# A hybrid attention and MoE layer on one core: expert weights through ten 2 MB buffers instead of five of 4 MB, router loads issued later, one wait dropped

## The chip, the cores and the metric

One core of a Trainium2 chip runs the whole program. Five engines matter: TensorE (PE, with PEld for its weight loads), VectorE (DVE), ScalarE (ACT), GpSimd (POOL) and SyncE (SP), whose queue issues every DMA here; the core's 16 DMA engines move the data. The metric is device microseconds (us) of one execution. MB is 10^6 bytes and MiB is 2^20 in what follows; the GB/s of the profile are 10^9 bytes per second.

## The reference, cut to what matters

One layer on 256 tokens of width 2048, in float32: an input projection, three attention branches (MoBA, NSA, GLA) whose outputs are gated and merged, the output projection `w_out`, a residual, and a mixture of 32 experts of which every token takes 2. Only the expert part reads much memory:

```python
def expert_block(args):
    toks, e = args
    xb = ht[toks]
    return (jax.nn.silu(xb @ w_gate[e]) * (xb @ w_up[e])) @ w_down[e]
...
y = jax.ops.segment_sum(y_rows * row_w[:, None], row_tok, num_segments=T)
return rmsnorm(x + y, final_norm_g)
```

`w_gate` and `w_up` are 2048 x 512 for each expert, `w_down` is 512 x 2048, each 4 MiB; 32 experts hold 384 MiB (402.65 MB), and the kernel reads all of it once.

## The kernel before

**Ahead of the experts.** Weights of the projections and of `w_out` come in units of 1 MiB. SP loads unit u into one of three `raw` buffers; ACT copies it to its high part `whi` (L1181), DVE subtracts to get the low part `wlo` (L1481) and adds 1 to `s_lo`; PE then runs 24 matmuls on it (eight triples, L629 to L631) and adds 1 to `s_use`. ACT may write `whi` of unit u only when `s_use` is at least u-2, so when unit u-3 is done. SP issues the load of unit u when `s_lo` has reached u-2. The last 16 units, from `U_WO` on, are `w_out`: four column groups g of four units qd (L947 to L973). Between the first and the second of them PE transposes the last piece of the merged branches (`turn_merged`, L826), for which DVE must have merged it (L1530, L1532), and DVE does that only after the `wlo` of the second `w_out` unit.

SP's program around the first `w_out` units (L480 to L502): the loop index i is the unit's number in `w_out`. At i = 0 it waits for `s_use` to reach `U_WO` (every earlier unit computed) and issues five loads for the router (`rw`, `g2r`, `rbb`), whose buffers are free from then on. At i = 2 it has the same wait for the reload of x, at i = 3 it loads `g2b`. From i = 6 on single experts of the first buffers of expert weights follow the `w_out` loads, and 14 more MiB as the attention's buffers come free. PE reads `g2r` after unit 1 (L966), DVE scales `rw` by it (L1711), and the router's logits of the first group need that (L934).

**The experts.** They are taken four at a time (`QUAD`), in 8 quads. A quad is 12 bays of 4 MiB: 8 of gate and up by turns (4 kk x 2) and 4 of down. A bay holds for each of the four experts [128 partitions x 2048 floats], one DMA of 1 MiB each, in runs of 8 KB (L478). Bays go through a ring of `NSLOT` = 5 buffers, 20 MiB in all. SP waits on `s_bay` before it refills a buffer (L528), PE waits on `s_land` of the buffer (L1020) and adds 1 to `s_bay` after the bay's matmuls (L1036, L1085). Four experts of 32 slots each stand side by side on PE's columns, so a bay is 16 matmuls of 32 x 512 (32 records in the trace).

**The end.** In the last quad the four down bays are cut by output columns instead: bay c holds 512 columns of all rows (L470), in runs of 2 KB, so that PE can finish column block c (`down_last`), scatter it to the tokens (L1105), and ACT and DVE can add it, square it and multiply by the final gain (L1835, L1392, L1813) while the next block is coming. The last of them is waited for in four parts of 1 MiB (`s_tail`). Then come the final norm (L1854, L1858) and four output DMAs of 512 KiB in runs of 4 KB (L549).

PE also waits for `s_route` twice: at L993, before it reads the number of passes, and again at L1032 after its first expert bay.

Of the kernel before, what the change touches and what calls it, by code (L numbers as in the profile page):

```python
# [35 lines left out]
GU_BAYS, DN_BAYS = 8, FT  # L36
BAYS = GU_BAYS + DN_BAYS
NBAY = NQ * BAYS
NSLOT = 5
LAST_SLOT = (NBAY - 1) % NSLOT  # L40
SLOT_USES = [(NBAY - i + NSLOT - 1) // NSLOT for i in range(NSLOT)]
SLOT_USES[LAST_SLOT] -= 1
Y_SLOT = (NBAY - DN_BAYS - 1) % NSLOT
# [128 lines left out]
def build(nc, x, norm1_g, w_in, cmp_pe, cmp_w1, cmp_w2, gla_wa, gla_ba, gla_norm_g, w_br_moba, w_br_nsa,  # L172
          w_br_gla, w_out, norm2_g, rg_w, rg_b, re_w, re_b, e_gate, e_up, e_down, final_g, out):
    SCHED = schedule()
    with ExitStack() as ctx:
# [151 lines left out]
        UN = QUAD * USIZE  # L327
        REGION = (4, 2, 1, 0, 3)
# [62 lines left out]
        def _(sp):  # L391
# [70 lines left out]
            def load_bay_part(b, e):  # L462
# [3 lines left out]
                if n == NQ - 1 and i >= GU_BAYS:  # L466

                    j, c = e, i - GU_BAYS
                    quad, cols = slice(QUAD * n, QUAD * n + QUAD), slice(c * W, c * W + W)
                    sp.dma_start(bay[slot][:, j].rearrange("p (e n) -> p e n", e=QUAD),  # L470
                                 down_v[quad, j, :, cols].rearrange("e p n -> p e n")
                                 ).then_inc(s_tail[j] if c == DN_BAYS - 1 else s_land[slot], 16)
                    return
                if i < GU_BAYS:
                    src = (gate_v, up_v)[i % 2][ex, i // 2]
                else:
                    src = down_v[ex, i - GU_BAYS]
                sp.dma_start(bay[slot][:, e], src).then_inc(s_land[slot], 16)  # L478

            for i in range(4 * N_WG):  # L480
# [11 lines left out]
                if 6 <= i < 10:  # L492
                    load_bay_part(0, i - 6)
                if i in (11, 12):
                    load_bay_part(1, i - 9)
                if i == 0:
                    sp.wait_ge(s_use, U_WO)
# [10 lines left out]
            load_bay_part(*raw_part[load_of(U_END - 3) % 3])  # L508
            sp.wait_ge(s_lo, U_END - 1)
            load_bay_part(*raw_part[load_of(U_END - 2) % 3])  # L510
            sp.wait_ge(s_use, U_END - 2)
            load_bay_part(*lo_part[(U_END - 3) % 3])
            load_bay_part(*hi_part[(U_END - 3) % 3])
            sp.wait_ge(s_lo, U_END)
            load_bay_part(*raw_part[load_of(U_END - 1) % 3])
            sp.wait_ge(s_use, U_END - 1)
            load_bay_part(*lo_part[(U_END - 2) % 3])
            load_bay_part(*hi_part[(U_END - 2) % 3])
            sp.wait_ge(s_use, U_END)
            load_bay_part(*lo_part[(U_END - 1) % 3])  # L520
            sp.wait_ge(s_hg, TT * N_WG)
            load_bay_part(1, 1)
            load_bay_part(*hi_part[(U_END - 1) % 3])
            for e in range(QUAD):
                load_bay_part(4, e)
# [81 lines left out]
        def _(pe):  # L607
# [339 lines left out]
            for g in range(N_WG):  # L947
                banks = [(TT * g + t) % 4 for t in range(TT)]
                for qd in range(4):
# [14 lines left out]
                    if g == 0 and qd == 1:  # L964
# [58 lines left out]
            def gate_up(q, n, kk):  # L1023
# [27 lines left out]
            def down_last(q, c, j0=0, j1=FT):  # L1051

                n = NQ - 1
                if c == 0:
                    pe.wait_ge(s_hm, q * NQ + (n + 1))
                if c < DN_BAYS - 1:
                    w = landed(q, BAYS * n + GU_BAYS + c)
                else:
                    w = bay[LAST_SLOT]
                for j in range(j0, j1):  # L1060
                    if c == DN_BAYS - 1:
                        pe.wait_ge(s_tail[j], 16 * q + 16)
                    for e in range(QUAD):
                        last = mm(ps[SLOTS * e:SLOTS * e + SLOTS, 2 + c, :], hmid[:, j, SLOTS * e:SLOTS * e + SLOTS],
                                  w[:, j, e * W:e * W + W], start=j == 0, stop=j == FT - 1)
                if j1 == FT:
                    last.then_inc(s_bay, 1)
# [819 lines left out]
```

## Time and profile before

| | us |
|---|---|
| median of 3 runs (1967.09 to 1976.06) | 1968.24 |
| the profiled execution | 1974.26 |
| its span from first to last instruction | 1972.2 |
| outside of the span | 2.1 |
| PE busy | 1612.6 (82%) |
| DVE busy | 609.4 (31%) |
| ACT busy | 496.3 (25%) |
| DMA moved | 580.08 MB |

The busy PE is made of pipelined matmuls whose ends are modelled, so 82% is not PE at its peak. The row of slices on the page divides the span in 40 parts of 49.3 us each: the projections and the attention fill the first 18, `w_out` and the router the next 3, the experts the rest. In the chain of work that ended last PE has 55%, DMA 25% and SP's queue 17%.

### The profile page before, as it was taken

The numbers are of one execution on the slowest core, as the hardware profiler recorded it, in microseconds if no ns is written. First come the engines' busy times: TensorE is split into PE (matmuls) and PEld (weight loads), VectorE is DVE, ScalarE is ACT, GpSimd is POOL, SyncE is SP. The second block draws the span as 40 slices with busy tenths as digits, with TensorE's granted clock in tenths as the row PEclk, the third lists the DMA queues.
The fourth block names the chain that finished last, engine by engine and source line by source line (L and its number), as shares of the span: only waits on it lengthen the run. The fifth ranks groups of instructions, "written<-read, shape, count | busy, mean of one in ns | idle before, by whom it ended". The sixth has DMA issues, their size and how long they took to land.

```text
span 1972.2 us, 22042 instructions
## 1 busy us (share of the span) xinstructions
PE 1612.6 (82%) x9449; PEld 1064.8 (54%) x9449; DVE 609.4 (31%) x781; ACT 496.3 (25%) x594; POOL 9.4 (0%) x42
## 2 busy tenths in 40 slices
PE   7999999989999999997998656666675765756656
PEld 7999988878888888886873112121131211212111
DVE  4443566545555554553541100101010010100102
ACT  5333443345454433333430000000000000000001
POOL 1000000000000000000000000000000000000000
PEclk9999999999999999998999878888687777887887
DMA  7555554464335555556879999999999999999997
GB/s 233 187 191 185 167 172 160 129 213 148 124 123 172 193 190 193 183 189 215 293 309 410 422 421 421 421 421 421 421 421 421 421 421 421 421 421 421 421 390 258
DMA packets 179048, 580.08 MB, mean 294 GB/s; under 512 B 17560, under 2 KB 63100, under 8 KB 131216
## 3 DMA queue, kind: packets, MB, share of 16 engines
q1 hardware_dynamic: 178960, 578.80, 76.5%
q8 instruction: 68, 1.11, 0.2%
q14 instruction: 20, 0.16, 0.0%
HBM read 576.66 MB, written 2.10 MB: 293 GB/s over the span
## 4 chain that ended last, share of the span: by engine, by line
PE 55%; DMA 25%; SPq 17%; DVE 2%; issue 1%; ACT 1%; DVEq 0%; ACTq 0%
PE ps L629 14%; PE ps L630 14%; PE ps L631 14%; SPq L478 14%; DMA at<-in_expert_w_down_dram 9%; DMA at<-in_expert_w_up_dram 8%; DMA at<-in_expert_w_gate_dram 7%; PE ps L1036 4%; SPq L470 3%; PE ps L1085 2%; PE ps L768 1%; PE ps L1105 1%; PE ps L696 1%; PE ps L740 1%; DMA at<-in_w_in_dram 1%
## 5 line engine op out<-in xcount | busy, mean ns | idle before, releaser
L1036 PE MATMUL ps<-at,at 128*32 128x512 f32 x2048 | 324.7, 793 | 218.0 <-DMA at<-in_expert_w_up_dram 114.0
L1481 DVE TENSOR_TENSOR wlo<-at,whi 128x2048 fp32r<-128x2048 f32 x156 | 356.9, 2291 | 378.0 <-ACT whi L1181 378.0
L1181 ACT ACTIVATE whi<-at 128x2048 fp32r<-128x2048 f32 x156 | 298.1, 1914 | 323.5 <-PE ps L631 273.6
L1036 PEld LDWEIGHTS ps<-at,at 128*32 128x32 f32 x2048 | 79.8, 139 | 459.4 <-issue 295.8
L629 PE MATMUL ps<-whi,hThi 128*128 128x512 f32 x608 | 241.3, 397 | 0.0
L630 PE MATMUL ps<-wlo,hThi 128*128 128x512 f32 x608 | 238.4, 392 | 0.0
L631 PE MATMUL ps<-whi,hTlo 128*128 128x512 f32 x608 | 237.8, 391 | 0.0
L1085 PE MATMUL ps<-at,at 128*32 128x512 f32 x896 | 144.0, 802 | 83.8 <-DMA at<-in_expert_w_down_dram 80.4
L629 PE MATMUL ps<-hThi,whi 128*128 128x256 f32 x640 | 180.3, 282 | 1.0 <-DVE wlo L1481 1.0
L631 PE MATMUL ps<-hThi,wlo 128*128 128x256 f32 x640 | 179.8, 281 | 0.0
L630 PE MATMUL ps<-hTlo,whi 128*128 128x256 f32 x640 | 179.8, 281 | 0.0
L1819 DVE TENSOR_TENSOR at<-at,ps 128x512 f32<-128x512 f32 x8 | 5.5, 687 | 522.3 <-PE ps L1036 522.3
L1085 PEld LDWEIGHTS ps<-at,at 128*32 128x32 f32 x896 | 33.4, 140 | 189.4 <-DMA at<-in_expert_w_down_dram 100.4
L631 PEld LDWEIGHTS ps<-whi,hTlo 128*128 128x128 f32 x608 | 114.2, 188 | 25.1
L1835 DVE TENSOR_TENSOR at<-at,ps 128x512 f32<-128x512 f32 x64 | 44.0, 688 | 270.8 <-PE ps L1105 270.8
L629 PEld LDWEIGHTS ps<-whi,hThi 128*128 128x128 f32 x608 | 114.4, 188 | 24.4
L630 PEld LDWEIGHTS ps<-wlo,hThi 128*128 128x128 f32 x608 | 114.4, 188 | 23.4
L1397 ACT ACTIVATE at<-ps 128x512 f32<-128x512 f32 x8 | 4.8, 597 | 479.9 <-PE ps L1036 479.9
L631 PEld LDWEIGHTS ps<-hThi,wlo 128*128 128x128 f32 x640 | 122.5, 191 | 0.0
L629 PEld LDWEIGHTS ps<-hThi,whi 128*128 128x128 f32 x640 | 120.5, 188 | 1.9 <-DVE wlo L1481 1.5
L630 PEld LDWEIGHTS ps<-hTlo,whi 128*128 128x128 f32 x640 | 120.1, 188 | 0.0
L1418 ACT ACTIVATE at<-ps 128x512 f32<-128x512 f32 x32 | 19.1, 597 | 273.5 <-PE ps L1085 202.9
(287 smaller groups left out, 1541.4 us busy)
## 6 DMA issues: line engine op xcount, KB each, us to landing
at<-in_expert_w_gate_dram SPq DMA_DIRECT2D x128, 1024.0 KB, 26.0
at<-in_expert_w_up_dram SPq DMA_DIRECT2D x128, 1024.0 KB, 26.4
at<-in_expert_w_down_dram SPq DMA_DIRECT2D x128, 1024.0 KB, 26.4
at<-in_w_in_dram SPq DMA_DIRECT2D x112, 1024.0 KB, 5.0
at<-in_w_out_dram SPq DMA_DIRECT2D x16, 1024.0 KB, 6.6
at<-in_w_br_moba_dram SPq DMA_DIRECT2D x8, 1024.0 KB, 5.2
at<-in_w_br_gla_dram SPq DMA_DIRECT2D x8, 1024.0 KB, 5.1
at<-in_w_br_nsa_dram SPq DMA_DIRECT2D x8, 1024.0 KB, 5.1
```

The costliest lines, as they stand in the source:

```text
L470: sp.dma_start(bay[slot][:, j].rearrange("p (e n) -> p e n", e=QUAD), down_v[quad, j, :, cols].rearrange("e p n -> p e n")).then_inc(s_tai ...
L478: sp.dma_start(bay[slot][:, e], src).then_inc(s_land[slot], 16)
L629: mm(o, ah, bh, start=start, stop=False)
L630: mm(o, ah, bl, start=False, stop=False)
L631: return mm(o, al, bh, start=False, stop=stop)
L696: mm(ps[:, 6, P:3 * P], q[:, P:T], k, start=True, stop=False)
L740: mm(o, v[:, 0], pt[:, 0:T], start=kind == "moba", stop=False)
L1036: last = mm(ps[SLOTS * e:SLOTS * e + SLOTS, i % 2, :], xgT[:, k, SLOTS * e:SLOTS * e + SLOTS], w[:, e, j * FF:j * FF + FF], start=k == 0, ...
L1085: last = mm(ps[SLOTS * e:SLOTS * e + SLOTS, 2 + c, :], hmid[:, j, SLOTS * e:SLOTS * e + SLOTS], w[:, e, c * W:c * W + W], start=j == 0, st ...
L1181: A(whi[:, slot], raw[:, rslot], ACT.Copy).then_inc(s_hi, 1)
L1481: v.tensor_tensor(wlo[:, slot], raw[:, rslot], whi[:, slot].bitcast(F32), ALU.subtract).then_inc(s_lo, 1)
L1835: v.tensor_tensor(xc, xc, ps[:, 6 + t, :], ALU.add).then_inc(s_add, 1)
```

## The change

Three things are changed.

1. **Router loads.** The five loads of `rw`, `g2r` and `rbb` move from i = 0 to i = 4 of the `w_out` loads and lose their own wait for `s_use`; the wait at i = 2, for x, now stands ahead of them. PE transposes `g2r` after unit 4 instead of unit 1, and DVE scales `rw` correspondingly later.
2. **A wait.** The second wait of PE for `s_route` (L1032) is dropped.
3. **The ring.** A bay is 2 MiB: for each of the four experts [128 x 1024 floats], one DMA of 512 KiB in runs of 4 KB. A quad has 16 bays of gate and up and 8 of down, the ring has 10 buffers. The last quad's down weights come like the others, by rows, except the last 4 MiB (rows j = 3), which come as four DMAs of 1 MiB, one for each column block c, in runs of 2 KB. So PE runs j = 0 to 2 for all columns and then `down_end` (four matmuls) and the scatter for each c.

```diff
-GU_BAYS, DN_BAYS = 8, FT
-BAYS = GU_BAYS + DN_BAYS
+GU_BAYS, DN_BAYS = 16, FT
+BAYS = GU_BAYS + 2 * DN_BAYS
-NSLOT = 5
+NSLOT = 10
...
-        UN = QUAD * USIZE
-        REGION = (4, 2, 1, 0, 3)
+        UN = QUAD * USIZE // 2
+        REGION = (8, 9, 4, 5, 2, 3, 0, 1, 6, 7)
...
-                if n == NQ - 1 and i >= GU_BAYS:
+                if b >= NBAY - 2:
-                    j, c = e, i - GU_BAYS
+                    j, c = FT - 1, 2 * (b - NBAY + 2) + e % 2
...
+                    if e < 2:
+                        sp.dma_start(bay[slot][:, 2 * e:2 * e + 2].rearrange("p a n -> p (a n)")
+                                     .rearrange("p (e n) -> p e n", e=QUAD),
+                                     down_v[quad, j, :, cols].rearrange("e p n -> p e n")).then_inc(s_tail[c], 16)
...
-                    src = (gate_v, up_v)[i % 2][ex, i // 2]
+                    src = (gate_v, up_v)[i % 2][ex, i // 4][:, 1024 * (i // 2 % 2):1024 * (i // 2 % 2) + 1024]
...
-                    src = down_v[ex, i - GU_BAYS]
+                    j, half = divmod(i - GU_BAYS, 2)
+                    src = down_v[ex, j][:, 1024 * half:1024 * half + 1024]
                 sp.dma_start(bay[slot][:, e], src).then_inc(s_land[slot], 16)
+
+            def load_piece(r, e):
+
+                for x in (2 * (e % 2), 2 * (e % 2) + 1):
+                    load_bay_part(2 * r + e // 2, x)
...
                 if 6 <= i < 10:
-                    load_bay_part(0, i - 6)
+                    load_piece(0, i - 6)
...
-                if i == 0:
-                    sp.wait_ge(s_use, U_WO)
+                if i == 4:
                     sp.dma_start(rw[:, :, 0:GROUPS], rg_w[0].rearrange("(k p) n -> p k n", p=P)).then_inc(s_rw, 16)
...
-                    if g == 0 and qd == 1:
+                    if g == 1 and qd == 0:
 
                         pe.wait_ge(s_rw, 80)
...
-                for i in (2 * kk, 2 * kk + 1):
+                for i in range(4 * kk, 4 * kk + 4):
                     w = landed(q, BAYS * n + i)
-                    if n == 0 and i == 1:
-                        pe.wait_ge(s_route, 1)
-                    for j in range(4):
-                        k = 4 * kk + j
+                    for j in range(2):
+                        k = 4 * kk + 2 * (i // 2 % 2) + j
...
+            def down_end(q, c):
+
+                j, w = FT - 1, bay[(NBAY - 2 + c // 2) % NSLOT].rearrange("p a n -> p (a n)")
+                pe.wait_ge(s_tail[c], 16 * q + 16)
+                for e in range(QUAD):
+                    last = mm(ps[SLOTS * e:SLOTS * e + SLOTS, 2 + c, :], hmid[:, j, SLOTS * e:SLOTS * e + SLOTS],
+                              w[:, 2048 * (c % 2) + e * W:2048 * (c % 2) + e * W + W], start=False, stop=True)
...
-                        down_last(q, 0)
-                        scatter(q, n, 0)
-                        down_last(q, 1)
-                        scatter(q, n, 1)
-                        spread_g(q, 2)
-                        down_last(q, 2)
-                        spread_g(q, 3)
-                        down_last(q, 3, 0, 3)
-                        scatter(q, n, 2)
-                        down_last(q, 3, 3, 4)
-                        scatter(q, n, 3)
+                        down(q, n)
+                        for c in range(4):
+                            down_end(q, c)
+                            scatter(q, n, c)
+                            if 1 <= c < 3:
+                                spread_g(q, c + 1)
...
-                    if g == 0 and qd == 1:
+                    if g == 1 and qd == 1:
 
                         dve.wait_ge(s_g2t, 1)
```

SP's queue at the first `w_out` loads. Before, where `at_6144_56` is `raw`, `at_4096_50` the buffer of x, `at_2048_141` is `g2b` and the other targets belong to the router:

```order
L404 DMA at_6144_56<-in_w_out_dram 128x4x512 [waits s_lo]
L498 DMA at_576_145<-in_router_group_w_dram 128x16x4 [waits s_use]
L499 DMA at_576_145<-in_router_expert_w_dram 128x16x32
L500 DMA at_128_151<-in_norm_g_dram 16x128
L501 DMA at_36_150<-in_router_group_b_dram 128x4
L502 DMA at_36_150<-in_router_expert_b_dram 128x32
L404 DMA at_6144_56<-in_w_out_dram 128x4x512 [waits s_lo] x2
L488 DMA at_4096_50<-in_x_dram 128x2048 [waits s_use]
L488 DMA at_4096_50<-in_x_dram 128x2048
L404 DMA at_6144_56<-in_w_out_dram 128x4x512 [waits s_lo]
L491 DMA at_2048_141<-in_norm_g_dram 128x2048
L404 DMA at_6144_56<-in_w_out_dram 128x4x512 [waits s_lo] x3
```

After, at the same place:

```order
L404 DMA at_6144_56<-in_w_out_dram 128x4x512 [waits s_lo] x3
L495 DMA at_4096_50<-in_x_dram 128x2048 [waits s_use]
L495 DMA at_4096_50<-in_x_dram 128x2048
L404 DMA at_6144_56<-in_w_out_dram 128x4x512 [waits s_lo]
L498 DMA at_2048_141<-in_norm_g_dram 128x2048
L404 DMA at_6144_56<-in_w_out_dram 128x4x512 [waits s_lo]
L504 DMA at_576_145<-in_router_group_w_dram 128x16x4
L505 DMA at_576_145<-in_router_expert_w_dram 128x16x32
L506 DMA at_128_151<-in_norm_g_dram 16x128
L507 DMA at_36_150<-in_router_group_b_dram 128x4
L508 DMA at_36_150<-in_router_expert_b_dram 128x32
L404 DMA at_6144_56<-in_w_out_dram 128x4x512 [waits s_lo] x2
```

Three `w_out` loads now stand ahead of the first wait for `s_use`, where one stood; the router's five loads come after x, `g2b` and the fifth `w_out` load.

SP's queue at the last bays of the experts, before:

```order
L478 DMA at_8192_164<-in_expert_w_up_dram 128x2048 [waits s_bay]
L478 DMA at_8192_164<-in_expert_w_up_dram 128x2048 x3
L541 REGISTER_ALU
L470 DMA at_8192_165<-in_expert_w_down_dram 128x4x512 [waits s_bay]
L470 DMA at_8192_165<-in_expert_w_down_dram 128x4x512 x3
L541 REGISTER_ALU
L470 DMA at_8192_166<-in_expert_w_down_dram 128x4x512 [waits s_bay]
L470 DMA at_8192_166<-in_expert_w_down_dram 128x4x512 x3
```

After:

```order
L480 DMA at_4096_171<-in_expert_w_down_dram 128x1024 [waits s_bay]
L480 DMA at_4096_171<-in_expert_w_down_dram 128x1024 x3
L547 REGISTER_ALU
L480 DMA at_4096_62<-in_expert_w_down_dram 128x1024 [waits s_bay]
L480 DMA at_4096_62<-in_expert_w_down_dram 128x1024 x3
L547 REGISTER_ALU
L471 DMA at_4096_163<-in_expert_w_down_dram 128x4x512 [waits s_bay]
L471 DMA at_4096_163<-in_expert_w_down_dram 128x4x512
L547 REGISTER_ALU
L471 DMA at_4096_164<-in_expert_w_down_dram 128x4x512 [waits s_bay]
L471 DMA at_4096_164<-in_expert_w_down_dram 128x4x512
```

Runs of 1024 floats now reach up to the last two bays, and those are two DMAs each instead of four.

PE's queue after the last quad's gate and up, before, where `at_512_132` is `hmid`, the bays are `at_8192_...`, and L1105 is the scatter:

```order
L1064 MATMUL ps<-at_8192_163,at_512_132 32x512 [waits s_tail0]
L1064 MATMUL ps<-at_8192_163,at_512_132 32x512 x3
L1064 MATMUL ps<-at_8192_163,at_512_132 32x512 [waits s_tail1]
L1064 MATMUL ps<-at_8192_163,at_512_132 32x512 x3
L1064 MATMUL ps<-at_8192_163,at_512_132 32x512 [waits s_tail2]
L1064 MATMUL ps<-at_8192_163,at_512_132 32x512 x3
L1095 REGISTER_ALU
L1104 REGISTER_ALU [waits s_osb]
L1105 MATMUL ps<-at_512_129,at_256_135 128x512 [waits s_add]
L1104 REGISTER_ALU
L1105 MATMUL ps<-at_512_129,at_256_135 128x512 [waits s_add]
L1064 MATMUL ps<-at_8192_163,at_512_132 32x512 [waits s_tail3]
```

After, where L1084 is `down`, L1060 is `down_end` and L1107 the scatter:

```order
L1084 MATMUL ps<-at_4096_62,at_512_132 32x512 [waits s_land9]
L1084 MATMUL ps<-at_4096_62,at_512_132 32x512 x7
L1060 MATMUL ps<-at_4096_163,at_512_132 32x512 [waits s_tail0]
L1060 MATMUL ps<-at_4096_163,at_512_132 32x512 x3
L1097 REGISTER_ALU [waits s_STc]
L1106 REGISTER_ALU [waits s_osb]
L1107 MATMUL ps<-at_512_129,at_256_135 128x512 [waits s_add]
L1106 REGISTER_ALU
L1107 MATMUL ps<-at_512_129,at_256_135 128x512 [waits s_add]
L1060 MATMUL ps<-at_4096_163,at_512_132 32x512 [waits s_tail1]
L1060 MATMUL ps<-at_4096_163,at_512_132 32x512 x3
```

Before, the four rows j of a column block stand together, and the last block alone is split by `s_tail`; after, each of the four column blocks has its last four matmuls behind a wait of its own, with the scatter behind them.

## Rows read from the trace of the kernel before

**Rows 1.** The page's slices: PE's busy tenths, DMA's busy tenths, GB/s.
```profile
PE   7999999989999999997998656666675765756656
...
DMA  7555554464335555556879999999999999999997
GB/s 233 187 191 185 167 172 160 129 213 148 124 123 172 193 190 193 183 189 215 293 309 410 422 421 421 421 421 421 421 421 421 421 421 421 421 421 421 421 390 258
```

**Rows 2.** Waits, 1015 to 1972 us: who waited for whom, us, times, longest.
```profile
PE ps L1036 <- DMA at<-in_expert_w_up_dram: 114.0, 29, 5.9
...
PE ps L1036 <- DMA at<-in_expert_w_gate_dram: 104.0, 22, 6.4
...
PE ps L1085 <- DMA at<-in_expert_w_down_dram: 80.4, 21, 6.3
```

**Rows 3.** Stretches: length, busy PE, PEld, DVE, ACT, POOL, PE clock, DMA share, GB/s.
```profile
1967.00:1971.00 4.00, 0.00 (x0) 0.00 (x0) 0.00 (x0) 0.00 (x0) 0.00 (x0) 0.50 1.02 406
1050.00:1900.00 850.00, 552.89 (x3358) 178.86 (x3354) 67.39 (x147) 35.36 (x63) 0.00 (x0) 0.81 1.01 421
1906.00:1956.00 50.00, 35.48 (x175) 9.53 (x176) 6.42 (x12) 6.81 (x15) 0.00 (x0) 0.80 0.97 325
```

**Rows 4.** Stretches of 4 us inside the last of those.
```profile
1926.00:1930.00 4.00, 3.20 (x16) 0.86 (x8) 0.69 (x1) 0.60 (x1) 0.00 (x0) 0.95 1.05 380
...
1938.00:1942.00 4.00, 3.20 (x17) 0.69 (x10) 0.00 (x0) 1.21 (x3) 0.00 (x0) 0.74 1.03 270
```

**Rows 5.** DMA issues of the page: count, KB each, median us from issue to landing.
```profile
at<-in_expert_w_gate_dram SPq DMA_DIRECT2D x128, 1024.0 KB, 26.0
...
out_dram<-at SPq DMA_DIRECT2D x4, 512.0 KB, 4.0
```

**Rows 6.** Line L478 on SP's queue, ns min/median/max of one issue; L470 likewise.
```profile
L478 SPq DMA_DIRECT2D at<-in_expert_w_gate_dram x128: 327/2134/3075, 930.2 to 1871.4; - x128
...
L470 SPq DMA_DIRECT2D at<-in_expert_w_down_dram x16: 1047/3318/8970, 1884.8 to 1943.3; - x16
```

**Rows 7.** SP's queue in order of time at the first `w_out` loads: start, us, what.
```profile
880.61 0.38 SPq L404 DMA_DIRECT2D at<-in_w_out_dram  x1
904.55 0.38 SPq L498 DMA_DIRECT2D at<-in_router_group_w_dram  x1
...
908.49 0.98 SPq L404 DMA_DIRECT2D at<-in_w_out_dram  x2
```

**Rows 8.** ACT in order of time, same place; idle before and its releaser in brackets.
```profile
894.15 1.91 ACT L1181 ACTIVATE whi<-at 128x2048 fp32r<-128x2048 f32 x1
915.12 1.91 ACT L1181 ACTIVATE whi<-at 128x2048 fp32r<-128x2048 f32 x1 [19.07 <-DMA at<-in_w_out_dram]
```

**Rows 9.** DVE in order of time: same place, then once in each later column group.
```profile
883.79 2.29 DVE L1481 TENSOR_TENSOR wlo<-at,whi 128x2048 fp32r<-128x2048 f32 x1 [3.21 <-ACT whi L1181]
...
890.17 2.29 DVE L1481 TENSOR_TENSOR wlo<-at,whi 128x2048 fp32r<-128x2048 f32 x1 [2.89 <-ACT whi L1181]
...
963.69 0.69 DVE L1691 TENSOR_TENSOR at<-at,ps 128x512 f32<-128x512 f32 x1 [0.24 <-PE ps L631]
...
988.17 0.69 DVE L1691 TENSOR_TENSOR at<-at,ps 128x512 f32<-128x512 f32 x1 [0.25 <-PE ps L631]
```

**Rows 10.** PE in order of time: earlier transposes, unit 0, late transposes, end of `w_out`, first bays.
```profile
881.58 1.03 PE L826 MATMUL ps<-at,at 128*128 128x128 f32 x8
882.37 0.48 PE L629 MATMUL ps<-whi,hThi 128*128 128x512 f32 x1
...
904.36 0.39 PE L629 MATMUL ps<-whi,merged_hi 128*128 128x512 f32 x1
...
909.57 0.39 PE L631 MATMUL ps<-whi,merged_lo 128*128 128x512 f32 x1
...
922.05 1.97 PE L826 MATMUL ps<-at,at 128*128 128x128 f32 x8 [12.10 <-DVE at L1532]
...
1015.17 0.59 PE L945 MATMUL ps<-at,at 128*128 128x256 f32 x2
...
1031.18 7.07 PE L1036 MATMUL ps<-at,at 128*32 128x512 f32 x64
```

**Rows 11.** Stretches where the ring fills and is first full, columns as in rows 3.
```profile
1000.00:1034.00 34.00, 31.61 (x197) 25.72 (x199) 14.50 (x59) 11.17 (x16) 0.00 (x0) 1.00 0.90 362
...
1034.00:1036.00 2.00, 2.00 (x24) 0.59 (x20) 0.00 (x0) 0.00 (x0) 0.00 (x0) 1.00 0.66 197
1036.00:1038.00 2.00, 2.00 (x24) 0.45 (x16) 0.00 (x0) 0.00 (x0) 0.00 (x0) 1.00 0.84 299
```

**Rows 12.** PE in order of time at the end: gain rows, last matmuls, last scatter.
```profile
1951.75 1.12 PE L1077 MATMUL ps<-at,at 4*128 4x512 f32 x2
...
1957.73 1.06 PE L1064 MATMUL ps<-at,at 128*32 128x512 f32 x8
...
1959.67 1.98 PE L1105 MATMUL ps<-at,at 128*128 128x512 f32 x4 [0.87 <-ACT at L1418]
```

**Rows 13.** Stretches in which the last weights land, columns as in rows 3.
```profile
1956.00:1957.00 1.00, 1.00 (x3) 0.49 (x4) 0.02 (x1) 0.00 (x0) 0.00 (x0) 1.00 0.12 47
1957.00:1958.00 1.00, 1.00 (x6) 0.16 (x8) 0.83 (x2) 0.00 (x0) 0.00 (x0) 1.00 0.00 0
```

More of the change, by code:

```diff
@@ L507, in _ @@
             sp.wait_ge(s_lo, U_END - 2)
[L508 removed]
+            load_piece(*raw_part[load_of(U_END - 3) % 3])
             sp.wait_ge(s_lo, U_END - 1)
[L510 removed]
+            load_piece(*raw_part[load_of(U_END - 2) % 3])
             sp.wait_ge(s_use, U_END - 2)
[L512 to L513 removed]
+            load_piece(*lo_part[(U_END - 3) % 3])
+            load_piece(*hi_part[(U_END - 3) % 3])
             sp.wait_ge(s_lo, U_END)
[L515 removed]
+            load_piece(*raw_part[load_of(U_END - 1) % 3])
             sp.wait_ge(s_use, U_END - 1)
[L517 to L518 removed]
+            load_piece(*lo_part[(U_END - 2) % 3])
+            load_piece(*hi_part[(U_END - 2) % 3])
             sp.wait_ge(s_use, U_END)
[L520 removed]
+            load_piece(*lo_part[(U_END - 1) % 3])
             sp.wait_ge(s_hg, TT * N_WG)
[L522 to L523 removed]
+            load_piece(1, 1)
+            load_piece(*hi_part[(U_END - 1) % 3])
             for e in range(QUAD):
[L525 removed]
+                load_piece(4, e)
             for b in range(NSLOT, NBAY):
@@ L1049, in turn_mid @@
                 last.then_inc(s_ST, 1)
[L1051 to L1057, printed above, removed]
-                else:
[L1059 to L1067, printed above, removed]
+            def down_end(q, c):
[4 more added lines that the diff above has]
+                              w[:, 2048 * (c % 2) + e * W:2048 * (c % 2) + e * W + W], start=False, stop=True)
+                if c < 3:
+                    last.then_inc(s_dn, 1)
+                else:
+                    last.then_inc(s_bay, 2)
             def spread_g(q, c):
@@ L1080, in down @@
                 pe.wait_ge(s_hm, q * NQ + (n + 1))
-                for j in range(DN_BAYS):
-                    w = landed(q, BAYS * n + GU_BAYS + j)
-                    for c in range(4):
-                        for e in range(QUAD):
-                            last = mm(ps[SLOTS * e:SLOTS * e + SLOTS, 2 + c, :], hmid[:, j, SLOTS * e:SLOTS * e + SLOTS],
-                                      w[:, e, c * W:c * W + W], start=j == 0, stop=j == FT - 1)
-                        if j == FT - 1 and c < 3:
-                            last.then_inc(s_dn, 1)
-                    last.then_inc(s_bay, 1)
+                for j in range(DN_BAYS if n < NQ - 1 else DN_BAYS - 1):
+                    for half in range(2):
+                        w = landed(q, BAYS * n + GU_BAYS + 2 * j + half)
+                        for c in (2 * half, 2 * half + 1):
+                            for e in range(QUAD):
+                                last = mm(ps[SLOTS * e:SLOTS * e + SLOTS, 2 + c, :], hmid[:, j, SLOTS * e:SLOTS * e + SLOTS],
+                                          w[:, e, c % 2 * W:c % 2 * W + W], start=j == 0, stop=j == FT - 1)
+                            if j == FT - 1 and c < 3:
+                                last.then_inc(s_dn, 1)
+                        if j < FT - 1:
+                            last.then_inc(s_bay, 1)
+                if n < NQ - 1:
+                    last.then_inc(s_bay, 2)
             def scatter(q, n, c):
@@ L1123, in all_quads @@
                         down(q, n)
-                    if n < NQ - 1:
                         for c in range(4):
```

17 lines of the change are left out of this document (6 added, 11 removed).

## The prediction

> **What bounds the kernel now.** I read the slices first [rows 1]. From the 23rd slice to the 38th, 790 us, the DMA engines are full and move 421 or 422 GB/s, while PE is busy five to seven tenths of the time. Next comes who waits for whom [rows 2]: PE waits for expert weights 114.0, 104.0 and 80.4 us in the largest three rows, with no long wait the other way. So this stage, half of the span, lasts as long as its bytes take; what PE does in it costs nothing. Third come the stretches [rows 3]: 421 GB/s from 1050 to 1900 us, all in runs of 8 KB, and only 325 GB/s in the last 50 us, where the last quad's down weights come in runs of 2 KB. Ahead of this stage PE is full, except for one hole before 922 us [rows 10].
>
> The profiled execution took 1974.26 us, 6.0 more than the median of the runs shown, 1968.24. I add the differences to its own time and carry the sum over to the median.
>
> **Router loads moved: -14.7 us.** SP issues the load of `w_out` unit 0 at 880.61 and then nothing until 904.55, because the router's loads wait for `s_use` [rows 7]. Unit 1's load stands behind them and goes out at 908.49, and ACT, which waits 19.07 us for it, converts it from 915.12 on [rows 8]. DVE, PE's transposes behind DVE, and PE (idle 12.10 us) follow [rows 10]. With the change SP waits for `s_lo` alone: unit 1 goes out when DVE ends the `wlo` begun at 883.79, so at 886.1, and unit 2 at 892.5 [rows 9]. Both land before they are needed.
>
> PE's unit 0 runs from 904.36 to 909.8. Without the hole there follow eight transposes, 0.8 us as at 881.58, and units 1 to 3 at 5.46 us each (24 matmuls at the spacing of unit 0), so column group 0 ends at 927.0. Now the last group ends at 1015.17 and one group takes 24.48 us, the distance of the DVE rows at 963.69 and 988.17 [rows 9, 10]; three back from the end is 941.7. The difference is 14.7 us.
>
> What is late next? At 904.4 SP issues x (2 MiB) and at once unit 3, then `g2b`, unit 4, the router's five and unit 5. At about 400 GB/s unit 3 lands near 913, unit 4 near 918, unit 5 near 925. PE needs them converted (4.2 us) by 921.5, 927 and 932.5, which leaves 3 to 5 us each; this is the cover, and if it fails the gain shrinks by the miss. The transpose of `g2r` and DVE's scaling fall where both have slack, since ACT and DVE wait for PE there. All expert loads of this stage are tied to `s_lo` and `s_use`, so they shift by the same 14.7 us.
>
> **The dropped wait: 0.** PE has already passed the same condition on `s_route` at L993, ahead of its first expert bay, and nothing raises it again. The second wait is always fulfilled.
>
> **Runs of 4 KB: +32.1 us.** The trace before reads no weights in such runs. The bounds are 421 GB/s (8 KB) and 325 GB/s (2 KB) [rows 3]. The nearest row is that of the output: four DMAs of 512 KiB in runs of 4 KB, which is just the new size and shape, at 406 GB/s in 1967 to 1971 us [rows 3]; they write to memory instead of reading it. A second way: the best stretch in runs of 2 KB has 380 GB/s [rows 4], which is 86 ns for a run on one of 16 engines, against 311 ns for 8 KB at 421. A straight line between them gives 161 ns for 4 KB, again 406 GB/s. I take 406. Taken from the mean of 325 instead of the best stretch, the line gives 383.
>
> When PE begins with the experts, the ring's 20 MiB have nearly landed. Of the 384 MiB, 16 are the last quad's down weights, so 348 MiB or 364.9 MB stream in the new runs where 8 KB was: 866.7 us at 421, 898.8 at 406, so +32.1. Every 1 GB/s is 2.2 us. The fill itself, 12.3 MB in 1000 to 1034 us [rows 11], may lengthen by 1.1 us, counted whole.
>
> SP's issues double, from 384 to about 760. One that finds room takes 0.33 us; the median of 2.13 us is time in a full queue [rows 6]. A new one has 524288 B / 406 GB/s = 1.29 us, so SP keeps up. The queue held some 26 us of transfers [rows 5]; if it holds as many DMAs as before it is now 13 us, and PE's ring waits must stay below that, which finer buffers help.
>
> The Trainium skill has a measured figure for this size of run: in "DMA: Bandwidth & Descriptors", section "iDMA fabric — 4 AXI ports for 8 engines, asymmetric across TPBs", one load stream issued from SP with 1 MiB per DMA and 4 KiB rows moves 408.7 GB/s. By that figure the estimate for the 364.9 MB would be 892.8 us, a cost of 26.1 instead of 32.1, and the whole sum would be near +5. No run here shows reads in such runs yet.
>
> **The last quad: -7.7 us.** 12 of its 16 MiB of down weights, 12.58 MB, go from runs of 2 KB to runs of 4 KB: 38.7 us at 325, 31.0 at 406. The last 4 MiB stay as they are.
>
> **The first full ring: -1.6 us.** Between 1034 and 1038 us the engines run at 197 and 299 GB/s, because all buffers are full until PE has ended its first bay [rows 11]; against 421 this loses 1.06 + 0.58 us. PE takes 7.07 us for two bays [rows 10]. A buffer of half the size is free after 1.8 us instead of 3.5, ahead of the point at which the ring has landed, so the hole closes.
>
> **The end: +2.4 us.** The last weights land at 1956.8 [rows 13], and PE's last four matmuls start at 1957.73, 0.9 later [rows 12]. After the change each column block ends behind its own last MiB. These come 3.2 us apart (1.049 MB at 325 GB/s). PE's work for a block is 1.06 for the matmuls, 0.88 until the scatter, 1.98 for it and 0.56 for a gain row [rows 12]: 4.5 us, 3.9 without the gain row. Counted from the last landing, block 0 starts at -9.6, block 1 at -5.7, block 2 at -1.2, block 3 at +3.3. Against +0.9 that is 2.4 us more; from there the chain is the same.
>
> **Sum.** -14.7 + 0 + 32.1 + 1.1 - 7.7 - 1.6 + 2.4 = +11.6 us. The profiled execution would take 1985.9 us; at the level of the median 1968.24 + 11.6 = 1979.8 us.
>
> **Rivals.**
> - Runs of 4 KB cost less: 408 to 411 GB/s, since the two ways above rest on a write and on a stretch of 4 us. The sum is then between +7 and +1, 1969 to 1975 us.
> - The run's length does not matter to a full stream, and 325 GB/s has another cause (the four-part pattern, or its issues of 3.3 us [rows 6]). Then 421 stays: 0 in place of 33.2, and the last quad gains 8.8. The sum is -22.7, 1945.5 us: faster. Against it stands the output's 406 GB/s at a DMA share of 1.02, so with the engines full.
> - The stream suffers dips as the 2 KB stretch does (270 GB/s in four of its microseconds [rows 4]) and holds 395 GB/s: 923.8 us instead of 898.8, +25 more and 1 in the last quad, 2006 us.
> - The first change does not do what it says, because the cluster of x, `g2b` and router loads now stalls PE by as much as the old wait. Then 14.7 is missing: 1994.5 us.
> - SP becomes the bound. It decides from 1.29 us an issue; at 1.5 us, 720 issues in such runs add 0.21 us each, 150 us. The rows against it are the 0.33 us of an issue with room, and 26 us to landing, which only a queue well ahead can have.
>
> The Trainium skill speaks for this last kind of loss: "DMA: Bandwidth & Descriptors", section "Rules for kernel authors", asks for at least 1 MiB in a DMA for full bandwidth, and the change halves them. The trace bears it out for single transfers only, since a lone 512 KiB output DMA needs 4.0 us to land [rows 5], while queued ones fill the engines.
>
> **How the numbers follow.** The forecast has 0.50: its own spread (403 to 408 GB/s, 2 us at the end) puts 0.31 of it above +0.5% (9.8 us, about what a measurement of this kernel can tell from no change) and 0.19 within. The first rival has 0.22, all within; 421 GB/s has 0.09, faster; dips 0.08, the stall that stays 0.08 and SP as the bound 0.03, all slower. That makes 0.09 faster, 0.41 within, 0.50 slower. The range goes from 1965 (the first rival's end and 4 us of error in the other terms) to 1996 (the stall that stays, or 398 GB/s); 421 GB/s, the dips and SP as the bound, 0.20 together, are left out.
>
> **What would show it.** In the changed profile: no idle PE of 12 us ahead of the transposes at L826, the first expert matmul near 1016.5 instead of 1031.2, and three `w_out` loads issued before 893. Then the slices at a constant 406 GB/s instead of 421; this one number decides most. In the last 50 us 406 GB/s until some 13 us before the last landing; no stretch under 350 GB/s around the first full ring; PE's last four matmuls 3 us after the last landing. The prediction is wrong if the constant is 415 or more, if a new wait of ACT for `w_out` of over 5 us appears after 904, or if single slices of the stream fall below the others.

## The result and the profile after

| us | before | after |
|---|---|---|
| median of 8 runs | 1965.8 (1961.09 to 1976.06) | 1988.36 (1983.95 to 2004.26) |
| profiled execution | 1974.26 | 1989.7 |
| its span | 1972.2 | 1987.6 |

The ratio is 1.0125, 95% interval 1.0099 to 1.015: slower by 1.25%, which is 24.6 us of 1965.8. The forecast was slower by 11.6 us. The two profiled executions lie 15.4 us apart, and the medians 22.6.

The page's slices after, against [rows 1]:

```profile
PE   7999999989999999999995666566664666656665
...
DMA  7555545463334655558799999999999999999996
GB/s 236 181 190 190 170 169 169 133 207 130 127 126 169 211 191 191 190 180 290 273 393 397 391 401 408 409 405 405 410 409 406 408 409 408 409 406 409 409 409 254
```

The engines are as full as before, but no slice reaches 421. Most have 405 to 410, some 391 to 401. In stretches (columns as in [rows 3]): the ring's first filling, then nearly the whole stream, and the last quad down to its last 4 MiB:

```profile
1010.00:1020.00 10.00, 10.00 (x74) 6.70 (x77) 4.92 (x24) 1.88 (x2) 0.00 (x0) 0.83 1.03 413
1020.00:1030.00 10.00, 10.00 (x96) 4.11 (x90) 0.00 (x0) 1.88 (x2) 0.00 (x0) 1.00 1.03 408
...
1040.00:1900.00 860.00, 534.65 (x3274) 158.69 (x3266) 67.06 (x145) 35.36 (x63) 0.00 (x0) 0.84 1.03 406
1900.00:1930.00 30.00, 16.96 (x102) 3.66 (x102) 1.29 (x4) 0.95 (x2) 0.00 (x0) 0.83 1.03 408
1930.00:1950.00 20.00, 14.28 (x68) 2.86 (x68) 0.00 (x0) 2.01 (x4) 0.00 (x0) 0.74 1.03 409
```

The mean of 406 is not a constant. Two neighbouring stretches of 4 us from the same trace:

```profile
1124.00:1128.00 4.00, 3.27 (x16) 0.45 (x8) 0.00 (x0) 0.00 (x0) 0.00 (x0) 0.50 0.97 322
1128.00:1132.00 4.00, 2.66 (x16) 0.58 (x16) 0.00 (x0) 0.00 (x0) 0.00 (x0) 0.50 1.03 417
```

In this stream a packet in the trace is the read of one run by one of the 16 engines. Counted between 1060 and 1880 us, the 81227 reads of 4 KB take 162 ns in the median; 602 of them take over 1.3 times that, most of them in bursts. Before, the same count of the 8 KB reads gives 30. I call them slow packets below.

SP's queue at the first `w_out` loads, against [rows 7], PE there and at the first expert bays, against [rows 10], and ACT's longest wait for a `w_out` load:

```profile
879.44 12.25 SPq L404 DMA_DIRECT2D at<-in_w_out_dram  x3
903.38 0.82 SPq L495 DMA_DIRECT2D at<-in_x_dram  x2
...
908.34 10.14 SPq L505 DMA_DIRECT2D at<-in_router_expert_w_dram  x1
```
```profile
908.63 1.03 PE L832 MATMUL ps<-at,at 128*128 128x128 f32 x8
...
1016.42 7.07 PE L1040 MATMUL ps<-at,at 128*32 128x512 f32 x64
```
```profile
926.81 1.92 ACT L1177 ACTIVATE whi<-at 128x2048 fp32r<-128x2048 f32 x1 [5.80 <-DMA at<-in_w_out_dram]
```

Three `w_out` loads go out by 891.7, the transposes have no idle time ahead of them, and the first expert matmul comes at 1016.42 instead of 1031.18. SP stands 10.14 us in one of the router's loads, so unit 5, next behind them, goes out only at 920.63 and ACT waits 5.80 us for it. PE is not late for it: between 904 and 1015 us it has no idle time that ends with a `w_out` unit.

The end, with PE's column blocks and the last landing, against [rows 12, 13]:

```profile
1959.63 1.06 PE L1060 MATMUL ps<-at,at 128*32 128x512 f32 x8 [0.76 <-DMA at<-in_expert_w_down_dram]
...
1963.39 1.07 PE L1060 MATMUL ps<-at,at 128*32 128x512 f32 x8
...
1968.21 1.07 PE L1060 MATMUL ps<-at,at 128*32 128x512 f32 x8
...
1970.15 1.98 PE L1107 MATMUL ps<-at,at 128*128 128x512 f32 x4 [0.87 <-ACT at L1412]
...
1973.11 1.06 PE L1060 MATMUL ps<-at,at 128*32 128x512 f32 x8
```
```profile
1966.00:1968.00 2.00, 2.00 (x5) 0.48 (x3) 1.42 (x3) 0.55 (x2) 0.00 (x0) 1.00 0.11 42
1968.00:1969.00 1.00, 1.00 (x9) 0.16 (x8) 1.00 (x2) 0.00 (x0) 0.00 (x0) 1.00 0.00 0
```

The last weights arrive just after 1967, and PE's last four matmuls start 6 us later (0.9 before), because blocks 1 and 2, which have a gain row, take PE 4.8 and 4.9 us each (block 0, without one, 3.8). From the last bytes to the end of the span it is some 20.5 us, 15.4 before. The semaphore of the last DMA rises 0.6 us after its last bytes in both.

### The profile page after: what moved, and what is told of

Its sections match the earlier page's. It is cut to its first block, busy times and chain, and to the rows that moved or that the text cites. A ratio compares the mean times of both kernels' runs of the same rounds, so it can differ in the third digit from the quotient of the medians.

```text
span 1987.6 us, 22421 instructions
## 1 busy us (share of the span) xinstructions
PE 1603.2 (81%) x9449; PEld 1043.8 (53%) x9449; DVE 608.9 (31%) x781; ACT 496.1 (25%) x594; POOL 9.4 (0%) x42
## 4 chain that ended last, share of the span: by engine, by line
PE 55%; DMA 24%; SPq 17%; DVE 2%; issue 1%; ACT 1%; DVEq 0%; ACTq 0%
SPq L480 17%; PE ps L635 14%; PE ps L636 14%; PE ps L637 14%; DMA at<-in_expert_w_gate_dram 9%; DMA at<-in_expert_w_down_dram 7%; DMA at<-in_expert_w_up_dram 6%; PE ps L1040 3%; PE ps L1107 2%; PE ps L1084 1%; PE ps L1012 1%; PE ps L774 1%; PE ps L702 1%; PE ps L746 1%; DMA at<-in_w_in_dram 1%
## 5 line engine op out<-in xcount | busy, mean ns | idle before, releaser
L1040 PE MATMUL ps<-at,at 128*32 128x512 f32 x2048 | 327.1, 775 | 243.4 <-DMA at<-in_expert_w_up_dram 130.2
L1040 PEld LDWEIGHTS ps<-at,at 128*32 128x32 f32 x2048 | 65.8, 126 | 497.3 <-DMA at<-in_expert_w_up_dram 195.9
L1084 PE MATMUL ps<-at,at 128*32 128x512 f32 x992 | 149.4, 739 | 102.9 <-DMA at<-in_expert_w_down_dram 99.5
L1084 PEld LDWEIGHTS ps<-at,at 128*32 128x32 f32 x992 | 30.6, 122 | 215.0 <-DMA at<-in_expert_w_down_dram 153.8
L636 PEld LDWEIGHTS ps<-wlo,hThi 128*128 128x128 f32 x608 | 114.4, 188 | 23.2
```

What stands on the lines that cost most here:

```text
L636: mm(o, ah, bl, start=False, stop=False)
L1040: last = mm(ps[SLOTS * e:SLOTS * e + SLOTS, i % 2, :], xgT[:, k, SLOTS * e:SLOTS * e + SLOTS], w[:, e, j * FF:j * FF + FF], start=k == 0, ...
```

## The experiments

Twelve kernels ran in three sets, each set beside runs of the kernel before on its chip. "Moves" is short for the moved router loads and the dropped wait, "rows" for the kernel of the fourth line, which has the moves too. All times are ratios to the kernel before of the same set; 0.001 is 2.0 us. Rates are those of the stretch from 1100 to 1800 us of each profile, slow packets are counted from 1060 to 1880.

| kernel | ratio (interval) | GB/s | slow packets |
|---|---|---|---|
| moves only | 0.9932 (0.9907 to 0.9956) | 421 | 32 |
| ring only | 1.0187 (1.0153 to 1.0221) | 398 | 1597 |
| the change again | 1.0131 (1.01 to 1.0163) | 399 | 1320 |
| moves, last quad by rows of 8 KB | 0.9954 (0.9935 to 0.9974) | 421 | 31 |
| moves, 4 KB runs, 1 MiB DMAs | 1.005 (1.003 to 1.007) | 409 | 61 |
| rows, 4 KB runs, 512 KiB DMAs | 1.0078 (1.0048 to 1.0108) | 409 | 68 |
| rows, 8 KB runs, 64 partitions | 2546 to 2765 us against 1967.6 | 243 | 16 |
| moves, 2 KB runs, 1 MiB DMAs | 1.0363 (1.0326 to 1.04) | 385 | 1104 |
| rows, PE's order at the end turned | 0.9936 (0.9913 to 0.9959) | 421 | 32 |
| moves, last quad by column halves | 0.9924 (0.9895 to 0.9954) | 421 | 32 |
| 4 KB, halves apart in 4 MB buffers | 1.0078 (1.005 to 1.0106) | 409 | 91 |
| the change, halves in adjacent bays | 1.0053 (1.0036 to 1.0071) | 409 | 93 |

**Moves only.**

```diff
-                if i == 0:
-                    sp.wait_ge(s_use, U_WO)
+                if i == 4:
                     sp.dma_start(rw[:, :, 0:GROUPS], ...
```

> The kernel before with the router loads moved and the wait dropped, its ring of five 4 MB buffers kept. My theory: the hole of 12 us ahead of the transposes goes and nothing comes in its place, first expert matmul near 1016.5 us, stream at 421 GB/s; 14 to 15 us faster than before (ratio 0.9925). Rival, that a cluster of x, g2b and router loads stalls PE instead: within 3 us of before.

Measured: 1954.29 against 1966.65 us, ratio 0.9932, 13.4 us faster; its first expert matmul is at 1018.37. The theory holds and the rival falls. The start of the experts scatters by some microseconds between executions (1010 to 1021 us in the kernels with the moves, 1026 and 1031 in the two without; the kernel whose loads take 64 partitions each stands outside of this with 1029.89), so whole spans are not compared to better than that. Counted from the first expert matmul to the end of the span, the scatter is out: 941.0 us before, 941.2 with the moves.

**Ring only.** The reverse, on the changed kernel.

> The changed kernel with the router loads and the wait back where they stood before: the ring alone. My theory: the hole is back, the stream runs at 406 GB/s, and the time is that of the changed kernel plus 14 to 15 us, so 37 to 40 us above before by the medians measured (26 by the sum of the prediction). Rival, that the moved loads cost something in the changed kernel: less than 10 us above the changed kernel.

Measured: 1.0187, 36.8 us above before, against 1.0131 for the change again in the same set: 11 us, with intervals that overlap. That is under the 14 to 15 expected and just over the rival's 10, so this pair does not decide; it is in line with the moves' 13.4, which does.

**The change again.**

> The changed kernel once more, unchanged, on the same chip as the three others. The first measurement had medians 22.6 us above before, the profiled pair 15.4. My theory says that its executions scatter because of bursts of slow packets in the stream of 4 KB runs: ratio 1.008 to 1.015, with a spread of 10 us or more between its runs against some 5 for the kernels with 8 KB runs. Rival (chance of the first sample): the same spread as the others.

Measured: 1.0131 and a spread of 16 us. But the moves alone spread by 15 us (1948.12 to 1963.05) with 32 slow packets, so the kernels with 8 KB runs do not keep to the 5 us expected of them and the spread proves nothing. What tells the kernels apart is the stream: 399 GB/s with 1320 slow packets here, 406 with 602 in the first profile, 421 with about 30 in every kernel with 8 KB runs and all partitions. The first profile, at 406, was the better of the two.

**The last quad by rows of 8 KB.**

```diff
-                if n == NQ - 1 and i >= GU_BAYS:
-                    j, c = e, i - GU_BAYS
+                if b == NBAY - 1:
+                    quad, cols = slice(QUAD * n, QUAD * n + QUAD), slice(e * W, e * W + W)
...
+                        down(q, n)
+                        for c in range(4):
+                            down_end(q, c)
+                            scatter(q, n, c)
```

> The two first changes and, in the ring of five 4 MB buffers, the changed kernel's way of the last quad: down weights by rows in runs of 8 KB except the last 4 MiB, which come as four column blocks in runs of 2 KB. Everything else streams in runs of 8 KB. My theory (run length sets the rate, 421 against 325 GB/s): 12.58 MB go from 38.7 to 29.9 us and the end costs 2.4 to 4 more, so 5 to 6 us faster than with the first two changes alone, 20 us faster than before. Rival (the slow last 50 us come from something else than the runs of 2 KB): no faster than the first two changes alone, or 2 to 4 us slower.

Measured: 0.9954, in the middle 4 us slower than the moves alone, with intervals that overlap; the 5 to 6 us of gain that were expected are missing. The transfers did get faster (kernel with rows, a stretch of the last quad; then the moves alone):

```profile
1900.00:1910.00 10.00, 5.37 (x36) 1.24 (x32) 0.00 (x0) 0.00 (x0) 0.00 (x0) 0.84 1.01 422
```
```profile
1900.00:1910.00 10.00, 5.91 (x34) 2.02 (x30) 1.29 (x4) 2.36 (x4) 0.00 (x0) 0.82 1.01 336
```

but PE's end grew longer. PE of the kernel with rows:

```profile
1923.85 1.04 PE L1049 MATMUL ps<-at,at 128*32 128x512 f32 x8
...
1932.41 1.06 PE L1049 MATMUL ps<-at,at 128*32 128x512 f32 x8
...
1937.31 1.06 PE L1049 MATMUL ps<-at,at 128*32 128x512 f32 x8
```

Its last weights arrive before 1929 and its last block starts at 1937.31. The span ends at 1953.2, 24 us later, against 17 with the moves alone. From the first expert matmul it is 6.5 us less to the last landing and 7.7 us more from there to the end. So the faster bytes only moved the wait into the four blocks.

**PE's order at the end turned.** In that kernel the last four matmuls of block c+1 stand ahead of the scatter of block c.

```diff
+                        down_end(q, 0)
                         for c in range(4):
-                            down_end(q, c)
+                            if c < 3:
+                                down_end(q, c + 1)
                             scatter(q, n, c)
```

> The kernel with rows of 8 KB up to the last 4 MiB, and at its end PE's last four matmuls of column block c+1 put ahead of the scatter of block c, so that PE does not wait 0.9 us for ACT four times. Theory: that kernel lost at its end what it won in the last quad, because PE needs 4.9 us for a block while the last MiB land 2.5 us apart; with the order turned a block takes some 3.7 us, 3 us faster than that kernel, about equal to the moved loads alone. Rival, DVE or ACT sets the pace of the blocks: equal to that kernel within 1 us.

Measured: 0.9936, 3.5 us less than with rows, near the 3 expected, and in the profile PE has no idle time from block to block:

```profile
1928.29 1.98 PE L1089 MATMUL ps<-at,at 128*128 128x512 f32 x4
...
1932.25 1.98 PE L1089 MATMUL ps<-at,at 128*128 128x512 f32 x4
```

Blocks follow at 3.0 to 4.0 us. The intervals of the two kernels overlap; the timelines carry this reading.

**Runs of 4 KB in DMAs of 1 MiB.** The 4 MB buffers stay; each DMA takes half a row of two experts.

```diff
+                if b >= NSLOT:
+                    h, e2 = e % 2, e // 2 * 2
...
+                    sp.dma_start(bay[slot][:, e2:e2 + 2, 1024 * h:1024 * h + 1024],
+                                 src[:, :, 1024 * h:1024 * h + 1024].rearrange("e p n -> p e n"))
```

> The moved loads with the ring of five 4 MB buffers; from the sixth bay on each DMA brings the same half row (4 KB runs) of two experts instead of a whole row of one, so 1 MiB per DMA as before (348 MiB of the stream; last quad's down as before). Theory of run length: 399 to 409 GB/s whatever the DMA's size, 27 to 48 us slower than the moved loads alone, with bursts of slow packets. Theory of DMA size or count: 421 GB/s, equal to the moved loads alone within 3 us. Theory of the 2 MB buffers: the same, equal.

**Runs of 4 KB in DMAs of 512 KiB**, on the kernel with rows, still in 4 MB buffers:

```diff
-                sp.dma_start(bay[slot][:, e], src).then_inc(s_land[slot], 16)
+                for h in range(2):
+                    sp.dma_start(bay[slot][:, e, 1024 * h:1024 * h + 1024], src[:, 1024 * h:1024 * h + 1024]
+                                 ).then_inc(s_land[slot], 16)
```

> The kernel with rows of 8 KB up to the last 4 MiB, its 4 MB buffers kept, but every expert load cut into two DMAs of 512 KiB in runs of 4 KB. Theory of run length: the rate of the 1 MiB DMAs in 4 KB runs, within 2 GB/s; 28 to 48 us slower than the kernel with rows of 8 KB. Theory of DMA size: as slow while the one with 1 MiB DMAs is not. Theory of the 2 MB buffers: equal to the kernel with rows of 8 KB.

Measured: 1.005 against 0.9932 for the moves, +23 us, and 1.0078 against 0.9954 for the rows, +24 us. From the first expert matmul to the end the profiles give +21.2 and +25.4. Both streams run at 409 (1 MiB first, 512 KiB second):

```profile
1100.00:1800.00 700.00, 452.82 (x2626) 140.96 (x2630) 53.62 (x113) 28.25 (x50) 0.00 (x0) 0.78 1.03 409
```
```profile
1100.00:1800.00 700.00, 435.64 (x2649) 140.12 (x2648) 52.73 (x112) 27.05 (x48) 0.00 (x0) 0.82 1.03 409
```

So the run's length sets this rate: neither kernel has smaller buffers, and only the second has smaller DMAs. 364.9 MB at 409 instead of 421 is 25.5 us. Both came out somewhat under the expected 27 or 28, as the rate is at the best end of what was expected, and the bursts of slow packets that were expected with it did not come (61 and 68).

409 is also what the Trainium skill measured for reads in rows of 4 KiB ("DMA: Bandwidth & Descriptors", section "iDMA fabric — 4 AXI ports for 8 engines, asymmetric across TPBs": 408.7); the trace agrees. The Trainium skill's rule of 1 MiB for a DMA (same page, "Rules for kernel authors") made no difference in this full queue: 409 with 1 MiB and with 512 KiB.

**Runs of 8 KB in DMAs of 512 KiB**, which is only possible with 64 partitions each:

> The kernel with rows of 8 KB up to the last 4 MiB, but every expert load cut by partitions into two DMAs of 512 KiB, 64 partitions each, in runs of 8 KB. Theory of run length: 419 to 421 GB/s, equal within 4 us. Theory of DMA size: 28 us or more slower. A third way, that 64 partitions do not reach all ports alike, would show as a rate well under 400.

Measured: 2546 to 2765 us and 243 GB/s; a read of 8 KB takes 568 ns in the median instead of 312. The rate is the sign named for the third way; why 64 partitions have it is not shown. It says nothing on the size of a DMA; the pair above does.

```profile
1100.00:1800.00 700.00, 279.47 (x1624) 91.19 (x1628) 33.02 (x76) 17.82 (x32) 0.00 (x0) 0.69 1.02 243
```

**Runs of 2 KB**, a quarter row of all four experts in each DMA:

> The moved loads with the ring of five 4 MB buffers; from the sixth bay on each DMA brings a quarter row (2 KB runs) of all four experts, 1 MiB per DMA. Theory of run length with a fixed part for each run: undisturbed 375 to 380 GB/s, with bursts down to 325, so 95 to 256 us slower than the moved loads alone. Rival, that the slow last 50 us of the kernel before came from something peculiar to the end: 400 GB/s or more, at most 45 us slower.

Measured: 1.0363 against 0.9932, 85 us above the moves, and 385 GB/s. This is a little under the expected band, as the rate is above the 375 to 380 expected, and far from the rival's 45. Per run on one of 16 engines the three rates are 85.1, 160.2 and 311.3 ns for 2, 4 and 8 KB: 37.7 ns for each KB and 10 ns for each run, a straight line through the three.

So the 325 GB/s of the last quad before [rows 3] are not the price of 2 KB runs alone. Between 1906 and 1956 us there, a read of 2 KB takes 84 ns in the median, but 531 of 7819 are slow packets; in the stream of this kernel it is 698 of 131298 between 1100 and 1800 us.

**Where the slow packets come from.** The kernel with 512 KiB DMAs in 4 MB buffers, but first the left halves of all four experts, then the right ones; and the changed kernel with another order of its bays:

```diff
-                    src = (gate_v, up_v)[i % 2][ex, i // 4][:, 1024 * (i // 2 % 2):1024 * (i // 2 % 2) + 1024]
+                    src = (gate_v, up_v)[i // 2 % 2][ex, i // 4][:, 1024 * (i % 2):1024 * (i % 2) + 1024]
```

> The kernel of the 4 MB buffers with every load cut into two DMAs of 512 KiB in runs of 4 KB, but in each buffer first the left half rows of all four experts and then the right ones, as in the changed kernel, instead of both halves of a row one after the other. The changed kernel has 600 to 1600 slow packets in its stream and 400 to 406 GB/s, the kernel with adjacent halves 68 and 408.5. If the order of the half rows makes the bursts: over 400 slow packets and 400 to 406 GB/s here, 6 to 19 us slower than the kernel with adjacent halves. If it is the buffers of 2 MB: under 150 slow packets and 408 GB/s, equal to it.

> The changed kernel with its ring of ten 2 MB buffers, but in each group of four bays gate left, gate right, up left, up right instead of gate left, up left, gate right, up right. If the bursts come from half rows read long apart: fewer slow packets (half or less), 3 to 10 us faster than the changed kernel. If they come from the buffers of 2 MB, or from same halves of four experts in a row: as many, equal to the changed kernel within 3 us (ratio 1.010 to 1.016).

Measured: 91 and 93 slow packets, 409 GB/s in both. By its own expectation the first spoke for the 2 MB buffers as the cause. The second keeps these buffers and has no bursts either: its ratio is 1.0053 against 1.0131 for the unchanged order, 15 us faster where 3 to 10 were expected, with intervals that do not touch. So the 2 MB buffers alone are not the cause. In the changed kernel the right half of a gate or up row is read eight DMAs after its left half, with the other matrix between; with the right half four DMAs after the left (both kernels here) or next to it the bursts are gone.

The change again and the turned order ran on different chips. The profiles with the unchanged order speak against the chip as the cause, because they hold both cases: the halves of a down row are four DMAs apart in them. Counted by the DMA that lands next, only 75 of 602, 122 of 1320 and 179 of 1597 slow packets fall to down weights, which are a third of the reads. The sizes agree too. The time of the slow packets beyond the median, spread over 16 engines, is 8.0 us in the first profile of the change, 20.5 in the change again and 1.4 with the turned order, all from 1060 to 1880 us; from the first expert matmul to the end these executions take 971.2, 987.8 and 964.1 us. That the order makes the bursts is shown by this edit and by these counts together. By what mechanism, and whether the distance or the mixing of two matrices counts, is open. Four DMAs are not safe for quarter rows: those of the last quad before are four DMAs apart and have the 531 above, and the 2 KB kernel has 1104 with the parts of a row following one another.

**The last quad by column halves**, an attempt at something better than the moves alone: 12 MiB in runs of 4 KB, blocks 0 and 1 finished before the last 4 MiB.

```diff
+                    if m < DN_BAYS - 1:
+                        j, h = 2 * (m % 2), m // 2
+                        sp.dma_start(bay[slot][:, e].rearrange("p (j n) -> p j n", j=2),
+                                     down_v[ex, j:j + 2, :, 1024 * h:1024 * h + 1024].rearrange("j p n -> p j n")
+                                     ).then_inc(s_land[slot], 16)
```

> The moved loads, the ring of five 4 MB buffers in rows of 8 KB, and the last quad's down weights by halves of the columns: 12 MiB in runs of 4 KB (blocks 0 and 1 whole, then rows 0 and 1 of blocks 2 and 3), the last 4 MiB as four pieces in runs of 2 KB that belong to blocks 2 and 3 alone. Two of the four blocks are thus scattered before the last MiB land. Theory: 12.58 MB go from some 342 to 409 GB/s, 6 us, and the end stays as short as before: 5 to 8 us faster than the moved loads alone, ratio 0.989 to 0.991. Rival, the end costs as much as with rows: no faster than the moved loads alone.

Measured: 0.9924, median 1950.89, the lowest of all, but short of the 0.989 to 0.991 expected. The profile shows both parts of the theory, 409 GB/s in the last quad

```profile
1900.00:1910.00 10.00, 6.58 (x32) 1.57 (x32) 0.00 (x0) 0.00 (x0) 0.00 (x0) 0.66 1.03 409
```

and under 17 us from the last landing (1932.8) to the end (1949.3). But the interval covers that of the moves alone, so a gain over them is not shown. Both are faster than the kernel before and the changed one.

## Why the prediction came out as it did

The direction was right; the size was half of what was measured. Along a chain of kernels that differ in one thing each, in ratios times 1966 us: moves -13.4; last quad by rows +4.3; runs of 4 KB +24.4; buffers of 2 MB with halves in adjacent bays -4.9 (intervals overlap); the order of the half rows +15.3. Together they are by construction the +25.7 of the change again.

The profiled pair, 15.4 us apart, splits by the trace: the experts start 14.8 us earlier, from their first matmul to the last weights it takes 25.1 us more (23.9 were forecast, all terms of the stream together), and from there to the end 5.1 more (2.4 were forecast). So the forecast came within 4 us of this one pair. The pair lies closer together than the medians because the profiled execution of the kernel before is 8.5 us above its median, and that of the change 1.3.

- **Router loads, -14.7.** Right: 13.4 by the runs, and in the profile 1016.42 against a forecast of 1016.5. The cover held for PE, though it was thinner than worked out: ACT waits 3.18 us for unit 3, 3.65 for unit 4 and 5.80 for unit 5. The last is over the 5 us that the prediction named as a sign of being wrong; it came because SP stood 10.14 us in a router load, a cost that the prediction did not count.
- **Dropped wait, 0.** Not tried apart; it is part of the moves.
- **Runs of 4 KB, +32.1.** "I take 406" was the mean of the profiled execution, but by luck, two errors against each other. Reads in such runs go at 409, which makes 25.5 us, so the term was too high by 6; that is the first rival's rate. The output DMAs and the straight line were good to 1%. The other bound, 325 GB/s as the rate of 2 KB runs, was not one: the stream of 2 KB runs holds 385. And the forecast had no term for the order in which half rows are read. That is the step that failed: the term was taken as one constant rate, and the order costs 15 us in the mean of executions and only some 6 in the profiled one (364.9 MB at 406 instead of 409 is 6.6). It lies in the prediction's own rival of dips, though smaller than priced there (395 GB/s) and from a cause it did not name. Slices of 391 to 401 beside 409 are also what the prediction named as a sign of being wrong.
- **SP as the bound; 1 MiB a DMA.** Rightly set low: with 512 KiB DMAs in 4 KB runs the stream holds 409 GB/s. The 4.0 us of [rows 5] were misread as those of a lone DMA; the four output DMAs are issued within 2.9 us, and no row shows one alone.
- **Last quad, -7.7.** The bytes did as forecast, 408 and 409 GB/s for 12 MiB. In the pair of kernels in 8 KB runs what they win is given back at the end.
- **First full ring, -1.6, and its filling, +1.1.** The hole is gone as forecast: 413 and 408 GB/s there. The longer filling was not separated from the rest.
- **The end, +2.4.** Mis-sized: 15.4 us from the last bytes to the end became 20.5, +5.1. The last MiB land 2.7 us apart instead of 3.2, so the first block begins 7.5 us before the last bytes, not 9.6; and a block with a gain row takes 4.8 to 4.9 us, not 4.5. The last matmuls start 6 us after the last bytes; 3.3 were forecast. Here the small buffers help, which neither the prediction nor the chain of ratios shows: from the landing of the last DMA to the end the profiles of four kernels with 2 MB buffers take 19.9 to 20.5 us, those of four with rows in 4 MB buffers and the same order at the end 23.2 to 24.0. In the kernel with rows PE still has 5.34 us of matmuls for the last 4 MiB bay by rows after it has landed, and its first block starts 2.5 us after its own MiB; with the change it is 1.92 us for the last 2 MiB bay, and the block starts at once.

## What to carry to other kernels

In a stage that only moves bytes, the smallest contiguous run of a transfer has a price, here 10 ns a run: cutting the row in two slowed the whole stream from 421 to 409 GB/s. Smaller buffers with fewer experts or rows in them would keep the run; that was not tried. Read a rate as a distribution over short stretches and not as one mean: a mean over a stretch with bursts, as the 325 GB/s here, is not the price of its shape. If a row must be cut, read its pieces near each other; here this was worth 15 us. Before making the last transfers faster, count what the engines still do for each of them after it has landed; that work is the new end.

## What was not expected

- Half a row read eight DMAs after the other half gives bursts of slow packets: 602, 1320 and 1597 in the three profiles with that order, against 61 to 93 in the four other streams of 4 KB runs, and 406, 399 and 398 GB/s instead of 409.
- Two DMAs of 64 partitions, one for each half, in place of one of 128: a read of 8 KB takes 568 ns in the median instead of 312, and the stream 243 GB/s instead of 421. The Trainium skill names a cause in "SBUF — State Buffer", section "Can I just issue two DMAs to hit both halves?": one transfer that spans all 128 partitions is the only way to reach all ports, two for its halves serialize. The trace agrees in that the rate is little over half; it does not show the ports themselves.
